# Summing the squares of the second RMSNorm: GpSimd adds the chunks, TensorE sums over partitions once

**Profiler page.** The page is one execution under the profiler, slowest core; times in us unless marked ns, Lnnn a source line. Parts: engine busy times, 40 slices in busy tenths (PEclk is TensorE's granted clock), DMA queues, the critical chain, the costliest instruction groups (busy, mean ns, idle before and its releaser), DMA issues.

```text
span 336.8 us, 6952 instructions; the slowest of 8 cores (334.4 to 336.8 us)
## 1 busy us (share of the span) xinstructions
PE 313.2 (93%) x2402; PEld 306.9 (91%) x2402; DVE 245.9 (73%) x413; ACT 170.1 (51%) x299; POOL 4.7 (1%) x10
## 2 busy tenths in 40 slices
PE   4267789999999999999999999999999999999996
PEld 1166678999999999998999999999999999999996
DVE  0679975899999999887799996696686754524520
ACT  1545544834455487666686663553644633332300
POOL 1200000000000000200000000000000000000000
PEclk9999999888888889999998888988988988989999
DMA  6999999999999999956377787478565587635000
GB/s 166 307 319 328 333 328 309 324 313 327 335 330 317 325 319 339 320 176 221 94 236 233 239 288 240 161 232 248 186 226 178 164 235 200 191 127 127 21 28 16
DMA packets 22644, 79.19 MB, mean 235 GB/s; under 512 B 2513, under 2 KB 3665, under 8 KB 22610
## 3 DMA queue, kind: packets, MB, share of 16 engines
q1 hardware_dynamic: 22610, 78.75, 73.9%
HBM read 77.69 MB, written 1.05 MB: 234 GB/s over the span
## 4 chain that ended last, share of the span: by engine, by line
PE 82%; DVE 5%; ACT 4%; issue 3%; DMA 3%; SPq 1%; POOL 1%; DVEq 0%; ACTq 0%; POOLq 0%
PE ps L857 26%; PE ps L861 25%; PE ps L860 25%; PE ps L869 3%; DMA cols_sb<-cols 3%; DVE ada L597 3%; ACT w_hi L418 1%; PE ps L883 1%; DVE h L645 1%; DVE h_lo L655 1%; PE ps L896 1%; ACT h_hi L455 1%; POOL rstd_col L394 1%; ACT sq L450 1%; ACT h L450 1%
## 5 line engine op out<-in xcount | busy, mean ns | idle before, releaser
L857 PE MATMUL ps<-h_hi,w_hi 128*128 128x258 f32 (+2 forms) x472 | 140.2, 297 | 9.0 <-DVE h_lo L633 8.4
L860 PE MATMUL ps<-h_lo,w_hi 128*128 128x258 f32 (+2 forms) x472 | 139.4, 295 | 0.0
L861 PE MATMUL ps<-h_hi,w_lo 128*128 128x258 f32 (+2 forms) x472 | 139.2, 295 | 0.0
L418 ACT ACTIVATE w_hi<-raw 128x1024 fp32r<-128x1024 f32 x95 | 99.4, 1050 | 38.1 <-PE ps L857 30.2
L662 DVE TENSOR_TENSOR w_lo<-raw,w_hi 128x1024 fp32r<-128x1024 f32 x95 | 114.6, 1217 | 2.0 <-ACT w_hi L418 1.7
L857 PEld LDWEIGHTS ps<-h_hi,w_hi 128*128 128x128 f32 x472 | 97.7, 207 | 10.7 <-issue 10.6
L861 PEld LDWEIGHTS ps<-h_hi,w_lo 128*128 128x128 f32 x472 | 97.8, 207 | 0.0
L860 PEld LDWEIGHTS ps<-h_lo,w_hi 128*128 128x128 f32 x472 | 97.7, 207 | 0.0
L857 PE MATMUL ps<-mid_hi,w_hi 128*128 128x256 f32 (+2 forms) x288 | 84.2, 292 | 0.0
L861 PE MATMUL ps<-mid_hi,w_lo 128*128 128x256 f32 (+2 forms) x288 | 83.5, 290 | 0.0
L860 PE MATMUL ps<-mid_lo,w_hi 128*128 128x256 f32 (+2 forms) x288 | 83.5, 290 | 0.0
(11 more groups left out here) (81 smaller groups left out, 181.1 us busy)
## 6 DMA issues: line engine op xcount, KB each, us to landing
raw<-weights SPq DMA_DIRECT2D x98, 512.0 KB, 6.8
ada<-ada_t SPq DMA_DIRECT2D x48, 512.0 KB, 15.0
x<-x_t SPq DMA_DIRECT2D x2, 520.0 KB, 6.4
out_t<-work SPq DMA_DIRECT2D x8, 128.0 KB, 3.6
cols_sb<-cols SPq DMA_DIRECT2D x1, 77.5 KB, 9.5
work<-c_row SPq DMA_DIRECT2D x1, 4.0 KB
```

The costliest lines, as they stand in the source:

```text
L418: act.activation(w_hi[:, n % SPLIT, :], raw[:, n % RAW, :], ACT.Copy).then_inc(w_hi_made, 1)
L857: first = pe.matmul(out_cols, hi, v_hi, start=start, stop=False)
L860: pe.matmul(out_cols, hi, v_lo, start=False, stop=False)
L861: op = pe.matmul(out_cols, lo, v_hi, start=False, stop=stop)
```

**Timings so far.**

| | before |
|---|---|
| time, median of 3 runs | 339.3 us (338.43 to 339.7) |
| the profiled execution: its time / its span | 338.29 us / 336.8 us |
| busy PE / PEld / DVE / ACT / POOL | 313.2 / 306.9 / 245.9 / 170.1 / 4.7 us |
| granted TensorE clock, by core | 0.911 to 0.919 |
| HBM | 79.19 MB moved, 234 GB/s over the span |
| chain that ended last | PE 82%, DVE 5%, ACT 4% |

**Task.**

```python
sh1, sc1, gt1, sh2, sc2, gt2 = split(silu(c) @ ada_w + ada_b, 6)
h = rmsnorm(x, ln_mix_g) * (1.0 + sc1) + sh1
b_gate, c_gate, xh = split(h @ sc_in, 3)
y = (b_gate * causal_dwconv(c_gate * xh, sc_conv)) @ sc_out
x = x + gt1 * y                                   # "x1" below
h = rmsnorm(x, ln_ffn_g) * (1.0 + sc2) + sh2      # mean of x1*x1 over D is needed here
u, g = split(h @ ffn_up, 2)
x = x + gt2 * ((silu(causal_dwconv(u, ffn_conv)) * g) @ ffn_down)
```

**Modification.** GpSimd adds the squared chunks 1 to 7 onto chunk 0, one after the other, each as soon as ScalarE has made it. The ring of three buffers becomes one for chunk 0, which is also the sum, and two for the others; ScalarE waits for GpSimd's adds before it reuses one of the two. TensorE does its three matmuls over the partitions once, behind the first output of the second v unit, after the seventh add, and VectorE's mean waits for that.

```diff
--- before.py
+++ after.py
@@ -112,6 +112,8 @@
 
 
 OPEN = 3
+
+SUM_AT = (1, 0)
 
 
 def mixer_out_step(d):
@@ -252,6 +254,10 @@
                 return sq[:, k - H_RING, :]
             return ring((NK - k) * Y_RING, Y_RING - 1, N1)
 
+        def sq_of(d):
+
+            return sq[:, 0 if d == 0 else 1 + (d - 1) % (SQ_RING - 1), 0:N2]
+
         def c_copy(k):
             return ring(0, k % Y_RING, N1)
 
@@ -291,6 +297,7 @@
         pair_squared, squared = sem("pair_squared"), sem("squared")
         summed, mean_made, rstd_made = sem("summed"), sem("mean_made"), sem("rstd_made")
         rstd_spread, rstd_copied = sem("rstd_spread"), sem("rstd_copied")
+        squares_summed = sem("squares_summed")
         xr_made, h_made = sem("xr_made"), sem("h_made")
         scaled, h_hi_made, h_ready = sem("scaled"), sem("h_hi_made"), sem("h_ready")
 
@@ -394,8 +401,17 @@
                 pool.tensor_tensor(rstd_col[0:size, 0:groups], mean_sq[0:size, 0:groups], minus_half[0:size, 0:groups],
                                    ALU.pow).then_inc(rstd_made, 1)
 
-            for stage in range(2):
-                take_rstd(stage)
+            def add_squares(d):
+
+                pool.wait_ge(squared, d + 1)
+                if d > 1:
+                    pool.wait_ge(squares_summed, d - 1)
+                pool.tensor_tensor(sq[:, 0, 0:N2], sq[:, 0, 0:N2], sq_of(d), ALU.add).then_inc(squares_summed, 1)
+
+            take_rstd(0)
+            for d in range(1, NK):
+                add_squares(d)
+            take_rstd(1)
 
         @block.scalar
         def _(act):
@@ -407,8 +423,8 @@
             def square(d):
                 act.wait_ge(x1_made, d + 1)
                 if d >= SQ_RING:
-                    act.wait_ge(summed, 1 + d - SQ_RING + 1)
-                act.activation(sq[:, d % SQ_RING, 0:N2], x[:, d, HALO:N1], ACT.Square).then_inc(squared, 1)
+                    act.wait_ge(squares_summed, d - SQ_RING + 1)
+                act.activation(sq_of(d), x[:, d, HALO:N1], ACT.Square).then_inc(squared, 1)
 
             def split(n):
 
@@ -618,7 +634,7 @@
             def take_mean(stage):
 
                 groups, size = groups_of(stage)
-                dve.wait_ge(summed, 1 if stage == 0 else 1 + NK)
+                dve.wait_ge(summed, stage + 1)
                 dve.tensor_scalar(mean_sq[0:size, 0:groups], ps[0:size, SUMS:SUMS + groups, 0:1].rearrange("p g n -> p (g n)"),
                                   1.0 / D, RMS_EPS, ALU.mult, ALU.add).then_inc(mean_made, 1)
 
@@ -876,17 +892,13 @@
                 elif o == TILES - 1:
                     op.then_inc(w_used, 1)
 
-            def sum_squares(stage, slot, first, last):
+            def sum_squares(stage):
 
                 groups, size = groups_of(stage)
                 for g in range(groups):
-                    op = pe.matmul(ps[0:size, SUMS + g, 0:1], sq[:, slot, g * size:(g + 1) * size], ones[:, 0:1],
-                                   start=first, stop=last)
+                    op = pe.matmul(ps[0:size, SUMS + g, 0:1], sq[:, 0, g * size:(g + 1) * size], ones[:, 0:1],
+                                   start=True, stop=True)
                 op.then_inc(summed, 1)
-
-            def sum_chunk(d):
-                pe.wait_ge(squared, d + 1)
-                sum_squares(1, d % SQ_RING, d == 0, d == NK - 1)
 
             def spread_rstd(stage):
 
@@ -920,7 +932,7 @@
                 op = pe.matmul(ps[:, i, :], ones[0:1, :], c_row[:, i * D // 2:(i + 1) * D // 2], start=True, stop=True)
             op.then_inc(c_spread, 1)
             pe.wait_ge(squares_added, NK // 2)
-            sum_squares(0, 0, True, True)
+            sum_squares(0)
 
 
             spread_rstd(0)
@@ -983,10 +995,6 @@
                             out_products(i, [NK - 1])
                 else:
                     out_products(d, range(NK))
-                    if d == OPEN:
-                        for i in range(OPEN - 2):
-                            sum_chunk(i)
-                    sum_chunk(d - 2)
 
 
             for i in range(V_UNITS):
@@ -1000,12 +1008,11 @@
                         pe.wait_ge(x1_made, NK - SUMS + o + 1)
                     for k in chunks:
                         v_product(n, o, k, o * V_CHUNKS + k % V_CHUNKS)
-                    if i == 0 and o == 1:
-                        sum_chunk(NK - 2)
+                    if i == SUM_AT[0] and o == SUM_AT[1]:
+                        pe.wait_ge(squares_summed, NK - 1)
+                        sum_squares(1)
                     if i == 2 and o == 1:
                         spread_rstd(1)
-                if i == 0:
-                    sum_chunk(NK - 1)
             for o in range(V_GROUP, V_OUTS):
                 take_unit(U_UP + o)
                 for k in range(NK):
```

**Effect.** Slower: a run takes 1.7% more time than it did.

The changed kernel takes 344.1 us (median of 10 runs, 343.36 to 347.25) against 338.45 us for the kernel before in the same comparison (10 runs, 337.39 to 339.7): the ratio is 1.0174, 95% interval 1.0146 to 1.0202, so it is slower by 5.7 us.

The account below looks back on a forecast made before the run. The prediction took VectorE's pace up to its last h_lo, at 156.35 us, as the bound: 339.3 - 0.3 (TensorE's gain) + 1.8 (delay by GpSimd's adds) = 340.8 us, 8 times in 10 within 338.2 to 343.4 us.

Parts of the forecast that it names:

- the 3.4 us taken off TensorE: Before 156.35 us: seven groups of small products, 0.49 us each, leave TensorE; nearly all returns as waits, 0.3 us gained.
- The adds delay VectorE by 1.8 us: VectorE's packed stretch before h_lo: seven GpSimd adds, 3 to 5 us, counted at less than half as delay of the end.
- the low estimate: Seven GpSimd adds at an estimated 0.43 us each: 3 us, the lower end of 3 to 5 us.
- A shift in TensorE's clock: After TensorE's pauses: its granted clock may shift and add or take 1 us; no term in the sum.
- If the adds exclude VectorE fully: Adds and VectorE's instructions shut each other out: end 3 us or more later, 342 to 343 us; no chance given.

**Why the prediction was wrong.**

The prediction was 340.8 us with a range to 343.4 us; the change took 344.1 us, 5.7 us more than the 338.45 us of the kernel before. Below, "the stage" ends where TensorE starts the second up output that is made from h; by the medians of the eight cores it ended at 156.7 us before and at 162.1 us after.

**The main cause is that GpSimd's adds hold VectorE up, in the stretch in which VectorE has no slack.** No add stands in the chain of work that ended last, but each add of 128x258 makes one ada sum or v_lo (the low part of the v stage's input) of VectorE some 0.5 us longer (1.77 us instead of 1.21 for an ada sum of 128x1024). Six of them stand ahead of the last x1 and put it back by 3.2 us, the seventh behind it, and the mean is 3.7 us late (139.8 to 143.5 us, medians of eight cores). With the seven adds alone, and all sums left on TensorE, the same delay came: on cores at a full clock the stage ended at 160.2 to 160.7 us instead of at 156.5 to 157.7 us on the same chip, and over all executions there the cores at nearly full clock (0.975 or more on average) took 327.4 us instead of 325.1 us. With the adds left out VectorE started its last x1 at 134.2 to 136.4 us again.

**A second cause is TensorE's clock.** The change stretches both sides of one gap: TensorE, freed of seven groups of sums, arrives earlier, VectorE's x1 arrives later, and TensorE stands still for 1.44 and 2.55 us. Behind the second pause its granted clock falls to 0.50, the 1.2 GHz level, for up to 9 us, and a product costs about 0.22 us instead of 0.13. The way from the mean to the spread of rstd takes 4.2 us instead of 2.8 (medians; 2.3 to 5.2 by core, 2.3 being a core whose clock recovered early). That is 1.4 us. The changed kernel's own cores bear it out: the two whose clock recovered early (cores 5 and 6) ended the stage at 160.3 and 160.2 us, the other six at 161.9 to 163.2 us. With 11 and 19 products in the two pauses, and nothing else changed, the half clock was gone and the stage ended at 161.6 to 162.3 us, where the changed kernel on the same chip and at the same clock of 0.81 ended it at 162.0 to 164.7 us; cores at nearly full clock took 327.1 us there with the pauses filled and 329.0 us without.

The two make 3.7 + 1.4 = 5.1 us of the 5.3 us by which the stage ends later. Behind the stage the cores take 1.4 us longer still (medians 178.7 and 180.1 us to the end) at a granted clock of about 0.88 to 0.90 instead of 0.89 to 0.91 from 200 to 320 us. No run isolates why. The two profiled executions differ by these 6.7 us in all (338.3 and 345.0 us), the medians of ten by 5.7 us.

Point by point:

- *VectorE is the tighter engine in this stage, so the 3.4 us taken off TensorE come back as waits.* Right for the clock that the profile showed. With the adds left out the stage ended at 156.6 us on a core at full clock, as before. It holds for that clock only: on a chip where TensorE was at 0.81 in this stage, the kernel without the adds ended it at 157.6 to 158.1 us instead of 161.3 to 161.4, and took 0.989 of the time before.
- *The adds delay VectorE by 1.8 us, less than half of their own 3 to 5 us.* This is the step that failed. The term was mis-sized: it is 3.7 us, the whole of the low estimate and more, since nothing of it fell into idle time. VectorE was busy for 14.73 of 15 us there, so every hold-up had to show. The Trainium skill, "SBUF — State Buffer", "Who interferes with whom", says that an instruction of VectorE with two SBUF inputs contends with a GpSimd instruction that reads SBUF, and that one with at most one SBUF input outside the 2-port modes does not. The trace agrees with the first half: the ada sum and v_lo, with two SBUF inputs, grow by about 0.5 us behind an add. For the second half no run here has a case, as no x1 update, which reads PSUM and SBUF, ran while an add did.
- *A shift in TensorE's clock can add or take 1 us.* Named, but counted as zero. It cost 1.4 us in the stage, once the clock fell to 0.50. The prediction expected waits of 3.4 us and did not ask what TensorE's clock does after them. The Trainium skill, "TensorE: Matmul & The Clock Gate", "What's actually happening", has the clock set by how busy the array has been of late, with half the clock for an idle one; the fall to 0.50 behind the 1.44 and 2.55 us of pause agrees.
- *If the adds exclude VectorE fully, the end is at 342 to 343 us.* The mechanism was right, the time too low, because the pauses' price was missing.
- *The size of the loss depends on the chip, which the prediction did not foresee.* On a chip where most cores of the kernel before (130 of 184) had a mean clock of about 0.91, the same change cost 0.55% (0.15 to 0.96%). A likely reason, not shown on that chip, is that TensorE at 0.81 limits the stage itself, has 3.5 us to gain from the sums, and pays for adds and half clock with them.

**What to carry to other kernels.**

Work moved to an idle engine isn't free if it holds up the busiest one: look for the busy engine's operations with two SBUF inputs in that stretch, as the ada sums and v_lo here, and where the busy share is near one, count for each moved operation what it takes from them (here 3.7 us for seven adds). Work taken off an engine that another engine will hold back anyway buys waits, and on TensorE waits can have a price of their own in the clock (here 1.4 us in the stage); look for the first thing in its fixed order that others need, here the spread of rstd. And compare cores of the same clock pattern by a time inside the kernel when the total scatters with the pattern.

**What was new about the hardware.**

- A GpSimd add of 128x258 in float32 showed 0.91 to 1.43 us in the timeline, up to 2.18 us, the wait for VectorE's running instructions included, and made one of VectorE's next two longer by about 0.5 us (an ada sum from 1.21 to 1.77 us).
- TensorE's granted clock fell to 0.50 behind pauses of 2.0 to 2.1 us, some single and some with one of 1.2 us ahead, and behind one of 2.55 us with one of 0.8 to 1.55 us ahead; the stretch lasted from 3 to 9 us on cores that paused for the same time. Behind a single pause of 2.08 us on another core, in the kernel without the adds, it stayed at 1.0.
- The pattern of 0.81 and 1.0 differs from chip to chip and from core to core for one and the same kernel: in one execution of the kernel before, the spans of its cores ran from 323.4 us (clock 0.995) to 336.4 us (0.909). The Trainium skill, "TensorE: Matmul & The Clock Gate", "Seeing it yourself", tells of a limiter that takes a whole die to 13/16 of the clock, which is this 0.81. In that execution two cores of a die had it and the other two, at 0.990 and 0.995, did not; what starts and ends it here no run shows.
